# The weighted x of the SSD branch split from its PSUM bank by ScalarE and VectorE, with another order of steps

**Profile.** The page is one execution under the profiler, slowest core; times in us unless marked ns, Lnnn a source line. Parts: engine busy times, 40 slices in busy tenths (PEclk is TensorE's granted clock), DMA queues, the critical chain, the costliest instruction groups (busy, mean ns, idle before and its releaser), DMA issues.

```text
span 466.0 us, 6040 instructions; the slowest of 8 cores (459.9 to 466.0 us)
## 1 busy us (share of the span) xinstructions
PE 442.0 (95%) x2365; PEld 370.3 (79%) x2365; DVE 290.9 (62%) x338; ACT 247.0 (53%) x348; POOL 219.7 (47%) x99
## 2 busy tenths in 40 slices
PE   4899999997999999999999999999999999998987
PEld 2799889876888878788888888788888878876765
DVE  1782469678878517736376449574442975798682
ACT  3772745827563624872432725855635374455761
POOL 0425272367366753664445427516556544552204
PEclk8599999998999999999999999999999999999899
DMA  7947252275324722442233415123253652157781
GB/s 189 347 163 213 103 152 76 66 198 171 109 91 135 227 90 92 122 149 91 91 135 136 135 47 176 59 82 105 83 176 133 211 198 91 45 185 273 242 276 63
DMA packets 18652, 66.73 MB, mean 143 GB/s; under 512 B 2080, under 2 KB 2368, under 8 KB 18624
## 3 DMA queue, kind: packets, MB, share of 16 engines
q1 hardware_dynamic: 18288, 65.74, 43.6%
q10 hardware_dynamic: 336, 0.61, 0.4%
HBM read 65.80 MB, written 0.54 MB: 142 GB/s over the span
## 4 chain that ended last, share of the span: by engine, by line
PE 79%; DVE 6%; DMA 5%; ACT 4%; issue 3%; POOL 3%; SPq 0%; ACTq 0%; DVEq 0%
PE F L966 43%; PE O L973 14%; PE F L973 6%; PE R L980 5%; PE R L1069 4%; POOL sb_w_split L364 3%; DMA sb_dec<-cs_d 2%; DMA sb_early<-x 2%; PE R L1018 2%; PE O L1053 2%; DMA sb_w_stage<-w_units 1%; PE R L1078 1%; DVE sb_X L364 1%; ACT sb_w_split L474 1%; PE R L1076 1%
## 5 line engine op out<-in xcount | busy, mean ns | idle before, releaser
L364 POOL TENSOR_TENSOR sb_w_split<-sb_w_stage,sb_w_split 128x1024 fp32r<-128x1024 f32 x79 | 196.2, 2497 | 198.2 <-ACT sb_w_split L474 198.1
L966 PE MATMUL F<-sb_X,sb_w_split 128*128 128x512 f32 (+1 forms) x1056 | 228.2, 373 | 0.3 <-POOL sb_w_split L364 0.3
L966 PEld LDWEIGHTS F<-sb_X,sb_w_split 128*128 128x128 f32 x1056 | 186.0, 190 | 34.8 <-POOL sb_w_split L364 1.4
L474 ACT ACTIVATE sb_w_split<-sb_w_stage 128x1024 fp32r<-128x1024 f32 x85 | 89.5, 1058 | 117.4 <-PE F L966 59.6
L706 DVE SCALAR_TENSOR_TENSOR sb_cv<-F,sb_cst,sb_cv 128x1023 f32<-128x1023 f32 (+2 forms) x60 | 76.8, 1281 | 57.6 <-ACT sb_cv L546 56.2
L973 PE MATMUL O<-sb_w_split,sb_X 128*128 128x512 f32 x318 | 81.8, 402 | 0.0
L973 PEld LDWEIGHTS O<-sb_w_split,sb_X 128*128 128x128 f32 x318 | 58.9, 192 | 11.8 <-issue 0.2
L814 DVE TENSOR_TENSOR sb_xd<-sb_cv,sb_xd 128x896 fp32r<-128x896 f32 x16 | 32.5, 2032 | 0.6
L556 ACT ACTIVATE sb_cv<-sb_cv,sb_cst 128x1024 f32<-128x1024 f32 x16 | 18.4, 1151 | 21.1 <-DVE sb_cv L706 21.1
L546 ACT ACTIVATE sb_cv<-F,sb_cst 128x1024 f32<-128x1024 f32 x20 | 22.0, 1102 | 11.4 <-PE F L966 11.4
L803 DVE TENSOR_TENSOR sb_cv<-R,sb_ddt 128x512 f32<-128x512 f32 x16 | 11.0, 687 | 24.1 <-PE R L980 24.1
(11 more groups left out here) (213 smaller groups left out, 461.6 us busy)
## 6 DMA issues: line engine op xcount, KB each, us to landing
sb_w_stage<-w_units SPq DMA_DIRECT2D x92, 512.0 KB, 3.6
sb_kv<-w_units SPq DMA_DIRECT2D x6, 512.0 KB, 4.9
sb_ga<-w_units SPq DMA_DIRECT2D x6, 512.0 KB, 5.7
sb_early<-x SPq DMA_DIRECT2D x4, 512.0 KB, 10.7
sb_dec<-cs_d SPq DMA_DIRECT2D x4, 512.0 KB, 5.1
sb_cv<-x SPq DMA_DIRECT2D x3, 512.0 KB, 14.5
sb_dec<-x SPq DMA_DIRECT2D x2, 512.0 KB, 17.8
sb_early<-c_w SPq DMA_DIRECT2D x2, 512.0 KB, 7.8
```

The costliest lines, as they stand in the source:

```text
L364: return eng.tensor_tensor(weights(w, 1), raw_weights(w), weights(w, 0).bitcast(f32), ALU.subtract)
L474: nc.scalar.activation(weights(w, 0), raw_weights(w), ACT.Copy).then_inc(w_high, 1)
L966: last = nc.tensor.matmul(bank, weights(w, wp)[:, k * P:(k + 1) * P], X[:, xp, k, tokens], start=(k == 0 and wp == 0 and xp == 0), stop=(k ...
```

**Timings so far.**

- time, median of 3: 467.73 us (467.68 to 468.7)
- profiled execution, its own time: 468.01 us
- its span, slowest core (all: 459.9 to 466.0): 466.0 us
- TensorE (PE) busy: 442.0 us, 95%
- PE weight loads: 370.3 us, 79%
- VectorE (DVE) busy: 290.9 us, 62%
- ScalarE (ACT) busy: 247.0 us, 53%
- GpSimd (POOL) busy: 219.7 us, 47%
- PE busy in the first 20 us: 11.80 us
- PE busy from 430 to 466 us: 28.39 us

**Reference program.**

```python
def reference(...):
    h = rms_norm(x, norm_gain)
    q, k, v, z_a, z_s, xbc, dt_raw, gate_pre = jnp.split(h @ w_in, offsets, axis=-1)
    o_a = window_attention(q, k, v, q_gain, k_gain, sinks)
    branch_a = (o_a * silu(z_a)) @ w_attn_proj
    y_s = ssd_mixer(xbc, dt_raw, conv_w, conv_b, dt_bias, a_log, d_skip)
    branch_b = rms_norm(y_s * silu(z_s), ssd_norm_gain) @ w_ssd_proj
    g_a, g_b = jnp.split(sigmoid(gate_pre + b_gate), 2, axis=-1)
    return x + (g_a * branch_a + g_b * branch_b) @ w_out

def ssd_mixer(...):
    xs, bm, cm = split(silu(causal_conv(xbc, conv_w) + conv_b))
    dt = softplus(dt_raw + dt_bias);  a_cs = cumsum(dt * -exp(a_log))
    y_diag = (cm . bm) * exp(seg) * dt @ xs
    chunk_states = einsum(bm, decay_to_end * dt, xs)      # the weighted x
    y_off = cm @ scanned states * exp(a_cs)
    return y_diag + y_off + d_skip * xs
```

**Change tried.** In `TR` of an x unit the product with the weights goes back into its PSUM bank instead of `cv`. ScalarE copies it from there into the high part of `xd`, one copy for each bank; VectorE then subtracts that from the bank to give the low part and releases the bank after it. A convolution no longer waits for `xd_ready`, since `cv` is free after the transposition. STEPS is in another order.

```diff
--- before.py
+++ after.py
@@ -91,26 +91,27 @@
 
 
 STEPS = """
-XT0 XT1 XT2 A0z XT3 A1z XT4 A0y XT5 A1y XT6 XT7 A0x A1x A0w CONV0 SILU0 DT CONV1 A1w own own own DTT own
-A2a C0 TR0 C1 C2 KPREP C3 CCONV CS LOADGA SILU1 A2b CST CSILU own CONV2 own own TR1 CSB0 SILU2 own DECMIN0
-A3a A3b TR2 CONV3 own own CB0 DECEXP0 own own DECMUL0 ST0 SILU3
-A4a QSQ TR3 own A4b CONV4 QPREP own own SILU4 KT own
-A5a A5b own CSB1 TR4 own CONV5 own QT SILU5 own
-A6a ST1 A6b TR5 own Y0 own CONV6 SILU6 DECMIN1
-A7a CB1 YT0 own CONV7 A7b TR6 own YSQ0 own DECEXP1 own own SC0 own SILU7
-A8a A8b TR7 CONV8
-A9a own ST2 own PT0 SILU8 CONV9 A9b TR8
-A10a own PV0 SILU9 own A10b CSB2 DECMUL1 CONV10 TR9 own
-A11a own A11b CONV11 SILU10 own ST3 own TR10
-A12a Y1 SILU11 A12b TR11 own own CONV12 own SC1
-A13a SILU12 DECMIN2 own A13b TR12 own CONV13 PT1
-A14a PV1 SILU13 ST4 DECEXP2 CB2 TR13 own A14b CONV14 YT1 own
-A15a YSQ1 own OT SILU14 A15b own DECMUL2 TR14 own CONV15 own SILU15
-A16a ST5 A16b TR15 CSB3 own own own Y2 CONV16 own own
-A17a LOADGB SILU16 DECMIN3 CB3 YT2 A17b TR16 DECEXP3 own YSQ2 CONV17 SILU17 own
-A18a A18b DECMUL3 CONV18 SILU18
-A19a TR17 own CONV19 A19b own ST6 SILU19 TR18 ssd0 TR19 ssd0 ssd0 ssd0 ssd0 own own own ST7 own GATEB Y3 ssd0 LOADX YT3
-ssd1 ssd1 YSQ3 ssd1 ssd1 RMS MERGE0 ssd0 ssd0 ssd1 MERGE1 ssd1 MT0 ssd1 ssd1 out1 out0 MT1 out1 out0 out0 out1 out0 out1
+XT0 XT1 XT2 A0z XT3 A1z XT4 A0y XT5 A1y XT6 XT7 A0x A1x A0w CONV0 SILU0 DT CONV1 A1w own own DTT own SILU1 TR0 own
+A2a KPREP C0 C1 C2 C3 CS CCONV CST A2b own own CSB0 own TR1 CONV2 CSILU own
+A3a SILU2 A3b own TR2 own DECMIN0 CONV3 own KT own DECEXP0 CB0
+A4a SILU3 CONV4 A4b own ST0 own SILU4 own QSQ own TR3 own
+A5a QPREP A5b DECMUL0 CSB1 own own TR4 own CONV5
+A6a SILU5 ST1 A6b own TR5 own CONV6 LOADGA own Y0
+A7a QT YT0 A7b DECMIN1 SILU6 own CB1 YSQ0 own TR6 CONV7 DECEXP1 own own
+A8a SC0 A8b CONV8
+A9a SILU7 SILU8 own TR7 A9b ST2 own PT0
+A10a CONV9 own SILU9 PV0 own CSB2 TR8 CONV10 A10b TR9 own
+A11a DECMUL1 A11b own CONV11 own SILU10 ST3 own Y1 SILU11
+A12a own TR10 A12b TR11 own own own SC1 DECMIN2 CONV12 own SILU12 own
+A13a A13b TR12
+A14a PT1 CONV13 A14b SILU13 own PV1 YT1 own CONV14 YSQ1 own OT
+A15a ST4 own SILU14 TR13 A15b CB2 CONV15 own DECEXP2 CSB3 own own TR14
+A16a ST5 DECMUL2 Y2 SILU15 own DECMIN3 TR15 A16b YT2 CB3 own DECEXP3 CONV16 own
+A17a SILU16 A17b own DECMUL3 CONV17 SILU17 TR16
+A18a own A18b TR17
+A19a CONV18 own SILU18 CONV19 A19b own ST6 own TR18 LOADGB ssd0 SILU19 YSQ2 ssd0 TR19 own own own ssd0 own ST7 ssd0
+ssd0 GATEB Y3 ssd1 ssd0 ssd1 YT3 YSQ3 ssd1 ssd1 RMS MERGE0 LOADX ssd0 ssd0 MERGE1 ssd1 ssd1 ssd1 MT0 ssd1 MT1 out1 out1
+out0 out0 out0 out0 out1 out1
 """
 
 
@@ -345,6 +346,7 @@
             "zs_ready", "za_ready", "ga_sum", "ga_ready", "gb_sum", "gb_ready", "rms_sum", "rms_rt", "merge_ready", "mt_done",
             "m_hi", "m_lo", "out_ready")
 
+        xw_ready, xd_hi = sems("xw_ready", "xd_hi")
         bank_taken = sems("bank_taken0", "bank_taken1")
 
         dve_step, act_step = sems("dve_step", "act_step")
@@ -541,8 +543,6 @@
                     act.wait_ge(unit_done, UNIT_OF_A[n] + 1)
                     if n >= 2:
                         act.wait_ge(tr_done, n - 1)
-                        if not is_b(n - 2):
-                            act.wait_ge(xd_ready, x_unit(n - 2) + 1)
                     nc.scalar.activation(cv[:, n % 2, :], flat(F[:, 2 * (n % 2):2 * (n % 2) + 2, :]), ACT.Identity,
                                          scale=C("conv_w", 4 * XBC[n] + 3, 4 * XBC[n] + 4)).then_inc(conv_tap, 1)
                 elif kind == "SILU":
@@ -564,6 +564,14 @@
                     p = s[1]
                     act.wait_ge(st_done, p + 1)
                     nc.scalar.activation(state[:, (p % 2) * 256:(p % 2 + 1) * 256], R[:, 0, 0:256], ACT.Copy).then_inc(bank_taken[0], 1)
+                elif kind == "TR":
+                    u = x_unit(s[1])
+                    pair = slice((u % 2) * P, (u % 2 + 1) * P)
+                    if u % 2 == 0 and u:
+                        act.wait_ge(st_done, u // 2)
+                    for b, (t0, t1) in enumerate(((0, 4), (4, PRIOR))):
+                        act.wait_ge(xw_ready, 2 * u + b + 1)
+                        nc.scalar.activation(xd[:, 0, t0:t1, pair], R[:, b, 0:(t1 - t0) * P].rearrange("p (t c) -> p t c", c=P), ACT.Copy).then_inc(xd_hi, 1)
                 elif kind == "DECEXP":
                     g = s[1]
                     act.wait_ge(dec_min, g + 1)
@@ -790,8 +798,6 @@
                     u = x_unit(s[1])
                     h2 = slice(2 * u, 2 * u + 2)
                     pair = slice((u % 2) * P, (u % 2 + 1) * P)
-                    weighted = cv[:, s[1] % 2, 0:PRIOR * P].rearrange("p (t c) -> p t c", c=P)
-                    to = weighted.rearrange("p t (h d) -> p t h d", d=HD)
                     own = slice((u % 4) * P, (u % 4 + 1) * P)
                     dve.wait_ge(tr_done, s[1] + 1)
                     dve.wait_ge(ddt_ready, 1)
@@ -799,19 +805,21 @@
                     def weight(t0, t1):
                         return ddt[:, t0:t1, h2].unsqueeze(3).to_broadcast([P, t1 - t0, 2, HD])
 
-                    rows = R[:, 1, :].rearrange("p (t h d) -> p t h d", h=2, d=HD)
-                    nc.vector.tensor_tensor(to[:, 0:4], R[:, 0, :].rearrange("p (t h d) -> p t h d", h=2, d=HD), weight(0, 4),
-                                            ALU.mult).then_inc(bank_taken[0], 1)
-                    nc.vector.tensor_tensor(to[:, 4:PRIOR], rows[:, 0:PRIOR - 4], weight(4, PRIOR), ALU.mult)
-                    nc.vector.tensor_tensor(xdt[:, own].rearrange("p (h d) -> p h d", d=HD), rows[:, PRIOR - 4],
-                                            heads(dt_all[:, OWN, h2], HD), ALU.mult)
-                    link(nc.vector.tensor_tensor(dx[:, own].rearrange("p (h d) -> p h d", d=HD), rows[:, PRIOR - 4],
-                                                 heads(C("d_skip")[:, h2], HD), ALU.mult))
-                    dve.sem_inc(bank_taken[1], 1)
-                    if u % 2 == 0 and u:
-                        dve.wait_ge(st_done, u // 2)
-                    link(nc.vector.tensor_copy(xd[:, 0, :, pair], weighted))
-                    nc.vector.tensor_tensor(xd[:, 1, :, pair], weighted, xd[:, 0, :, pair].bitcast(f32), ALU.subtract).then_inc(xd_ready, 1)
+                    own_rows = R[:, 1, 3 * P:].rearrange("p (h d) -> p h d", d=HD)
+                    for b, (t0, t1) in enumerate(((0, 4), (4, PRIOR))):
+                        rows = R[:, b, 0:(t1 - t0) * P].rearrange("p (t h d) -> p t h d", h=2, d=HD)
+                        weighted = nc.vector.tensor_tensor(rows, rows, weight(t0, t1), ALU.mult)
+                        if b == 0:
+                            weighted.then_inc(xw_ready, 1)
+                    nc.vector.tensor_tensor(xdt[:, own].rearrange("p (h d) -> p h d", d=HD), own_rows, heads(dt_all[:, OWN, h2], HD), ALU.mult)
+                    link(nc.vector.tensor_tensor(dx[:, own].rearrange("p (h d) -> p h d", d=HD), own_rows, heads(C("d_skip")[:, h2], HD), ALU.mult))
+                    dve.sem_inc(xw_ready, 1)
+                    for b, (t0, t1) in enumerate(((0, 4), (4, PRIOR))):
+                        dve.wait_ge(xd_hi, 2 * u + b + 1)
+                        link(nc.vector.tensor_tensor(xd[:, 1, t0:t1, pair], R[:, b, 0:(t1 - t0) * P].rearrange("p (t c) -> p t c", c=P),
+                                                     xd[:, 0, t0:t1, pair].bitcast(f32), ALU.subtract))
+                        dve.sem_inc(bank_taken[b], 1)
+                    dve.sem_inc(xd_ready, 1)
                 elif kind == "CB":
                     dve.wait_ge(cb_done, s[1] + 1)
                     link(nc.vector.tensor_tensor(cbm[:], R[:, 1, 0:P], C("tri"), ALU.mult))
```

**Effect.** The edit saved 0.52% of the run time.

The changed kernel takes 466.94 us in the median of 20 executions, the kernel before in the same series 468.82 us. Executions in which some of the cores ran at a lower clock, up to 523 us before and 517 us after, are left out of the ratios and of all means here: the ratio is 0.9948, interval 0.9927 to 0.9968, about 2.4 us faster. The profiled execution took 467.02 us.

The account below looks back on a forecast made before the run. TensorE was taken as the bound, computing 442.0 of 466.0 us. About 5.4 us of waits removed and 1 from the clock, against 3 us for banks held longer, gave about 3.5 us less: 464.2 us, range 460.5 to 469.

Parts of the forecast that it names:

- the tail: End of the kernel: 2.1 us waiting for the gating before y's last transposition covered, about 0.5 of 2.3 before output projection gone.
- the clock: TensorE's granted clock, 0.96 in the stretch around the first C·B product: about 1 us more to be gained.
- the banks held longer: PSUM banks held through copy and subtraction: some 0.8 us each at ST5–Y2 and QT–YT0, as much at other handovers, 3 us cost.
- The step that failed: VectorE's relief, about 1.9 us per x unit, 30 us in all, was claimed to lie hardly at all on the path.
- The wait before the first C·B product: TensorE's 2.8 us for banks released late behind the decay minimum should go, the new order putting the minimum after the weighting.
- The way to slower: ScalarE waits for VectorE, weights queue, GpSimd starves: TensorE loses some 0.5 us at 16 units, about 472 us; any slowdown over 0.3%: 0.19.

**Why the prediction was right in the time and wrong in the cause.**

The prediction was 464.2 us, 3.5 us below the time before as then known (467.73 us), in a range of 460.5 to 469. Measured were 466.94 us against 468.82, a ratio of 0.9948 (0.9927 to 0.9968), some 2.4 us. Range and direction held; one step of the argument failed, and three terms were mis-sized: the tail, the clock and the banks held longer. Two of them were too high as gains and one as a cost, so that the time came out this near is in part luck.

**The main cause.** VectorE is sooner done with each unit of x, and this pays only in an order of steps that uses it and that leaves room for the PSUM banks held longer. Neither half, as tried, is a gain by itself. The new order with the old weighting took 475.54 us (ratio 1.0124): TensorE's state products waited 6.0 us for the low part of the weighted x, against 0.85 us in the whole change. The new weighting in nearly the old order took 479.86 us (1.0225): TensorE waited 7.7 us for VectorE to release the banks. With both, and the high part still copied by VectorE, it took 470.28 us (1.0012); ScalarE's copy makes the rest of the way to 0.9948.

**The step that failed.** The prediction held that of VectorE's 30 us of relief hardly any is on the path, that the order brings the gain and the new weighting is its cost. At one order, the weighting is worth 1.0124 against 0.9948, about 8 us of 468. The prediction read the relief off the waits of the kernel before, whose order leaves VectorE time: TensorE waited 0.9 us there for the low part, on the mean of the cores, and 6.0 us with the same weighting in the new order, where the path runs through VectorE. The relief's size was right: cast and subtraction went from 49.9 to 20.0 us.

**The wait before the first C·B product** was 2.8 us and was to go with the fall of the clock behind it. It did: in the stretch from 80 to 120 us TensorE computes 39.71 us instead of 37.22, at a clock of 1.00 instead of 0.96. But it stood on four cores of eight, 1.4 us on the mean, and those four took 463.9 us, the other four 461.2. After the change seven of the eight cores take 461.4 us on the mean, and the eighth, 464.9 us, lost 3.8 us in one wait for the low part, before its state products. This is the largest gain that the traces show, but it is hardly all of it: over the timed executions not only the slowest core gained, from 466.8 to 464.7 us, but the mean core as well, from 463.1 to 461.0, and the fastest, from 459.0 to 457.2 (17 executions after the change, and 46 of the kernel before in later series), and a core without the wait had nothing to gain from its end. A timed run hasn't isolated it: moving the decay minimum alone, with the old weighting, took the wait away and made another, of 3.5 us (ratio 1.0051) or 4.0 us (1.0079), because ScalarE's steps behind the minimum came later with it.

**The clock** was to give 1 us. Where this wait stood, from 100 to 130 us, the granted clock rose from 0.97 to 1.00 on the mean of the cores, an estimated 0.9 us; in the tail, from 395 to 455 us, it fell from 0.98 to 0.955, an estimated 1.6 us the other way. Over the same executions the mean granted clock is 0.982 before and 0.980 after.

**The tail** was to give 2.1 us for the gating and 0.5 us before the output projection. The gating's wait did fall, from 2.04 to 0.07 us on the mean of the cores, though 0.75 us came back one step behind it. But a wait of 2.3 us for the last SiLU came in front of the last transposition of x, as ScalarE did the copies of the unit before and two weight copies first; and the merged rows, 2.6 us before, now cost 1.6 us at the second transposition and 1.6 us behind it. The tail gained nothing that the waits show. The old tail in the changed kernel gave 0.998 (0.9944 to 1.0016), which doesn't settle it.

**The banks held longer** were to cost 3 us: 0.8 us at each of two places where two steps in the banks follow each other, and as much again at other handovers. The two places cost 0.8 us (the transposition of y behind that of q) and 0.5 us (the output of a group behind a state); no other wait for a bank is longer than 0.3 us, as the order has weight units at the other places.

**The way to slower**, ScalarE standing while the weights queue behind it, was there in small: TensorE's waits for GpSimd's low parts of the weights went from 0.3 to about 1.7 us on the mean of the cores, far from 0.5 us at each of 16 units.

Still open is how the 2.4 us divide. The traces are of one execution each, their starts and tails differ by a microsecond or more from core to core, and in these two executions the mean core gained only 0.7 us (462.6 to 461.8) of the 2.1 us that it gained over the timed ones.

**What to carry to other kernels.**

An order of steps and the durations that it was fitted to are one thing: a kernel's waits price a faster operation only in the order that those waits came from. Try a change of the work and a change of the order in all four combinations before giving the credit to one; here both halves lose and the pair wins. And when a wait is to be removed by moving a step, follow what waits for that step on the other engines: twice in this study the wait came back under another name.

**What the runs showed of the hardware.**

The time of VectorE's operations with both inputs in SBUF depended on GpSimd. In the kernel before, the same decay minimum took 1.23 us when it started 0.20 us ahead of a GpSimd subtraction and 3.34 us when it started 0.15 us behind one; this sorted the eight cores, four of each kind, into those with and without the wait of 2.8 us. On the four, the minimum ended 3.49 us after the subtraction had begun, however far behind it started (0.15 to 1.97 us). In the changed kernel a rope product took 2.89 us on the slowest core, where it started 0.23 us behind a subtraction, and 0.68 or 0.69 us on the seven others.

The subtraction for the low part ran from 1.09 to 3.30 us with both inputs in SBUF, 2.03 us in the mean of the slowest core. Reading one input from PSUM, the two that replace it took 0.56 to 0.70 us each, with GpSimd as busy as before (216.9 against 219.7 us). At its fastest the one from SBUF was thus quicker than the two together, 1.09 against 1.25 us; what the PSUM operand saved, by these numbers, was the time beside GpSimd. So 12.5 of the 29.9 us of cast and subtraction came off by where an operand lies, not by work that was moved. A part of it went elsewhere: the decay products, with both inputs in SBUF, rose from 8.4 to 11.4 us.

The Trainium skill, SBUF — State Buffer, section "Who interferes with whom", says that a VectorE instruction with two SBUF inputs contends with a GpSimd instruction that reads SBUF, and that one with at most one SBUF input, outside the two-port modes, does not. The Trainium skill, SBUF — State Buffer, section "SBUF: two separate sides", says that whichever of the two starts first has the shared ports for the whole instruction and that the other is blocked. The traces agree: 1.23 us against 3.34 us by the order of the starts, and 0.56 to 0.70 us throughout for the subtraction from PSUM.
